# S5 layer of a two-layer network on one core: lag products in place of a chunk map, C loaded in rows of 4 KB, output blocks and strips ahead of both scans

## The chip, the core and the metric

One Trainium2 chip, one of its cores. Its engines are TensorE (PE: matmuls, and PEld: its weight loads), VectorE (DVE), ScalarE (ACT), GpSimd (POOL) and SyncE (SP), which here only issues DMAs. The metric is the device time of one execution in microseconds (us); below, "time" is that, and "span" is the time from the first to the last instruction in the profiled execution.

## The reference

A token sequence x of 256 rows and 1024 columns goes through two layers. Each layer turns a vector c into six rows of modulation, `mod = silu(c) @ w_ada + b_ada`, and applies two sub-blocks with normalisation, modulation and a gate. Layer 0 is an S5 state-space mixer and a dense SwiGLU, layer 1 is latent attention (MLA) and a mixture of experts. The change touches only the S5 mixer:

```python
# 64 groups of 16 channels, 64 complex states per group
dt = exp(log_dt);  ab = exp(a * dt);  bb = ((ab - 1) / a) * b        # complex
for t in range(256):
    h[t] = ab * h[t-1] + bb @ u[t]           # per group: 64 states <- 16 inputs
    y[t] = real(c @ h[t]) + d * u[t]         # 16 outputs <- 64 states
z = gelu(y)
gl = z @ w_glu
return gl[:, :1024] * sigmoid(gl[:, 1024:])
```

## The kernel before, in words

The order of the work on every engine is written out by hand, as one list of steps for each engine; semaphores tie the lists together. There is no scheduler.

**Blocks of eight steps.** The 256 time steps are 32 blocks of L = 8. With `j` for the block and `t` for the step in it, the output of a group is a product with the state at the end of the block before, through powers of `ab` (the tile O, `s5_out_map`, made from C by `o_base`, `o_turned` and `o_high`), plus products of the block's own inputs with the lagged maps `real(c ab^k bb)`, k = 0 to 7. The state at the end of every block comes from `state_inputs` (through the tile RTC, made from B by `r_base`, `r_turned`, `r_high`, `r_round` and `rt_copy`) and a scan over the 32 blocks on DVE (`scan`; two halves, 0 and 1, of 16 of the 32 group pairs).

**Strips and the chunk map.** `strips` multiplies O by B's tile BB and so makes all lagged maps of a group, one after the other along the columns: a strip of 8 x 16 columns on 16 partitions. A skip block (diagonal of d) is added to lag 0. `strip_copies` puts the strips into SBUF (`s_strip_a`, `s_strip_b`), and 96 small DMAs (`m_blocks`, L464) on the queues of SP, ACT and POOL shift each strip by lag i into row block i of the chunk map M (`s5_chunk_map`, 32 KB per partition, set to zero by POOL at L599). M then is, for each group, a block triangular matrix of 128 x 128, and one matmul with K = 128 per group (L849) does all lags of a block.

**PE's order at the end of the stage.** `outputs(hf)` for the two halves: a product with a zero part of M, which starts the PSUM banks (L839); the 32 products with M (L849), behind the DMAs; the 64 products with the states (L860), behind the half's scan. `turn_outputs` (DVE) turns the result, `gelus` (ACT) and `z_lo` (DVE) make its high and low part, and the GLU follows with three matmuls for each product of two float32 numbers (L661 to L663).

**Weights.** SP streams all weights through a ring of six raw tiles of 1 MB: first 20 units of `w_ada` (`ada(n)`, 16 records of L717 each; `wide(s)` copies a finished section out of PSUM and sends it by DMA into rows, `mod_rows` and `mod_columns` add the bias and turn it), then `w_glu` and the rest. ACT and DVE split each of those units into a high and a low part (`split_to`). SP's list has the copies of `m_blocks` in front of unit 4 of `w_glu`.

**C.** ACT's queue loads C with four DMAs of rows of 256 bytes (`c_nat`, L1383) after its first functions, PE turns it with eight 128 x 128 transposes (`c_rows`, L697) behind `ada(3)`, and ACT copies it out (`c_t`, L1487) before it does anything for the turned blocks.

## Time and profile before

| | us |
|---|---|
| median of 3 runs | 1051.25 |
| lowest and highest | 1046.99, 1054.61 |
| profiled execution: own time | 1051.84 |
| profiled execution: span | 1049.9 |
| busy in the span: PE, DVE, ACT, POOL | 969.5, 833.7, 644.5, 58.7 |
| first GLU matmul (L661) starts at | 148.74 |
| mean granted TensorE clock | 0.958 |

The page divides the span into 40 slices of 26.25 us and shows the busy share of each engine in tenths.
### The profile page before, as it was taken

To read this page: it belongs to the slowest core of one execution; us is meant where nothing else is said; L and a number is where in the kernel's file an instruction comes from. 1 tells how busy PE (TensorE), PEld (TensorE's weight loads), DVE (VectorE), ACT (ScalarE), POOL (GpSimd) and SP (SyncE) were. 2 spreads that over 40 slices of the span, in tenths; PEclk is the share of its full clock that TensorE was granted. 3 is DMA by queue.
4 is the path that set the end of the run, shared out by engine and by line. 5 is a ranking of instruction groups with operands and counts; after the bars stand their busy time and mean duration, and the time that the engine had idled before them with its cause. 6 is when DMAs were issued, how large, how long until landed. Compare 5 with 4: busy or idle time off the path is not lost.

```text
span 1049.9 us, 16710 instructions
## 1 busy us (share of the span) xinstructions
PE 969.5 (92%) x6370; PEld 802.5 (76%) x6371; DVE 833.7 (79%) x1056; ACT 644.5 (61%) x824; POOL 58.7 (6%) x122
## 2 busy tenths in 40 slices
PE   4468589899999999989999999999999999999995
PEld 2346268799999997867888888888888888888884
DVE  7386757658786876787678998989989898998994
ACT  3456346544344327565577867778687786867762
POOL 5000600001000000100200000000000000000000
PEclk8687689999999999999989999999999999999998
DMA  9653969569988776550469999999999999999961
GB/s 323 242 202 121 236 174 363 184 212 374 318 300 302 259 302 248 210 181 1 146 221 402 329 386 342 355 371 333 398 314 381 369 342 386 320 394 338 348 251 61
DMA packets 134209, 297.64 MB, mean 283 GB/s; under 512 B 9461, under 2 KB 40810, under 8 KB 133882
## 3 DMA queue, kind: packets, MB, share of 16 engines
q1 hardware_dynamic: 126026, 282.92, 75.4%
q0 software_dynamic: 3888, 7.96, 2.5%
q10 hardware_dynamic: 4224, 5.79, 1.9%
q8 instruction: 48, 0.79, 0.3%
q14 instruction: 23, 0.19, 0.1%
HBM read 291.06 MB, written 3.16 MB: 280 GB/s over the span
## 4 chain that ended last, share of the span: by engine, by line
PE 84%; DVE 3%; ACT 3%; SPq 1%; DMA 1%; issue 1%; DVEq 0%; ACTq 0%
PE ps L661 24%; PE ps L663 24%; PE ps L662 24%; PE ps L717 1%; DMA s_chunk_map<-s_strip_a 1%; PE ps L1231 1%; PE ps L798 1%; SPq L464 1%; PE ps L1073 1%; SPq L487 1%; PE ps L1204 1%; PE ps L1205 1%; PE ps L1182 1%; PE ps L764 1%; PE ps L849 1%
## 5 line engine op out<-in xcount | busy, mean ns | idle before, releaser
L2453 DVE TENSOR_TENSOR w_lo<-raw,w_hi 128x2048 fp32r<-128x2048 f32 x162 | 365.5, 2287 | 33.3 <-ACT w_hi L1710 33.3
L1710 ACT ACTIVATE w_hi<-raw 128x2048 fp32r<-128x2048 f32 x162 | 303.0, 1913 | 0.0
L661 PE MATMUL ps<-w_hi,xe_hi 128*128 128x512 f32 x448 | 177.4, 396 | 1.3 <-DVE xe_lo L2413 1.3
L663 PE MATMUL ps<-w_hi,xe_lo 128*128 128x512 f32 x448 | 175.3, 391 | 0.0
L662 PE MATMUL ps<-w_lo,xe_hi 128*128 128x512 f32 x448 | 174.7, 390 | 0.0
L1809 DVE TENSOR_TENSOR w_lo<-raw,w_hi 128x2048 fp32r<-128x2048 f32 (+3 forms) x59 | 131.5, 2247 | 27.1 <-ACT w_hi L1356 27.0
L1356 ACT ACTIVATE w_hi<-raw 128x2048 fp32r<-128x2048 f32 (+3 forms) x59 | 108.8, 1874 | 11.4 <-DMA raw<-in_mla_w_in 6.2
L661 PE MATMUL ps<-act_hi,w_hi 128*128 128x256 f32 x352 | 100.5, 286 | 1.9 <-DVE act_lo L1993 1.9
L663 PE MATMUL ps<-act_hi,w_lo 128*128 128x256 f32 x352 | 99.6, 283 | 0.0
L662 PE MATMUL ps<-act_lo,w_hi 128*128 128x256 f32 x352 | 99.6, 283 | 0.0
L661 PEld LDWEIGHTS ps<-w_hi,xe_hi 128*128 128x128 f32 x448 | 84.2, 188 | 18.3 <-issue 1.5
L663 PEld LDWEIGHTS ps<-w_hi,xe_lo 128*128 128x128 f32 x448 | 84.1, 188 | 17.9
L662 PEld LDWEIGHTS ps<-w_lo,xe_hi 128*128 128x128 f32 x448 | 84.2, 188 | 17.1
L661 PE MATMUL ps<-w_hi,e_hi 128*128 128x512 f32 x224 | 90.1, 402 | 0.0
L663 PE MATMUL ps<-w_hi,e_lo 128*128 128x512 f32 x224 | 87.6, 391 | 0.0
L662 PE MATMUL ps<-w_lo,e_hi 128*128 128x512 f32 x224 | 87.4, 390 | 0.0
L661 PEld LDWEIGHTS ps<-act_hi,w_hi 128*128 128x128 f32 x352 | 67.5, 192 | 4.4 <-issue 2.5
L662 PEld LDWEIGHTS ps<-act_lo,w_hi 128*128 128x128 f32 x352 | 67.5, 192 | 0.2
L663 PEld LDWEIGHTS ps<-act_hi,w_lo 128*128 128x128 f32 x352 | 67.5, 192 | 0.0
L663 PEld LDWEIGHTS ps<-w_hi,e_lo 128*128 128x128 f32 x224 | 42.0, 188 | 9.2
L717 PE MATMUL ps<-raw,c_bcast 128*32 128x256 f32 x448 | 35.9, 471 | 13.5 <-DMA raw<-in_w_ada 6.1
L662 PEld LDWEIGHTS ps<-w_lo,e_hi 128*128 128x128 f32 x224 | 42.2, 188 | 8.0
(452 smaller groups left out, 1588.9 us busy)
## 6 DMA issues: line engine op xcount, KB each, us to landing
raw<-in_moe_w_in SPq DMA_DIRECT2D x112, 1024.0 KB, 6.7
raw<-in_moe_w_out SPq DMA_DIRECT2D x56, 1024.0 KB, 8.0
raw<-in_w_ada SPq DMA_DIRECT2D x48, 1024.0 KB, 6.9
raw<-in_ffn_w_in SPq DMA_DIRECT2D x44, 512.0 KB, 6.6
raw<-in_ffn_w_out SPq DMA_DIRECT2D x11, 1024.0 KB, 7.9
raw<-in_ssm_w_glu SPq DMA_DIRECT2D x16, 512.0 KB, 11.4
raw<-in_mla_w_o SPq DMA_DIRECT2D x4, 1024.0 KB, 7.3
raw<-in_mla_w_uq SPq DMA_DIRECT2D x3, 768.0 KB, 6.4
```

Source lines behind the costliest of these rows:

```text
L464: eng.dma_start(M[GH * k:GH * (k + 1), part, c4, i:L, :, :], STRIPS[part][p0:p0 + GH, 0:L - i, :, :]).then_inc(done, 16)
L487: sp.dma_start(*part).then_inc(raw_in[slot], 16)
L661: mm(dst, st[0], mv[0], start=first, stop=False)
L662: mm(dst, st[0], mv[1], start=False, stop=False)
L663: return mm(dst, st[1], mv[0], start=False, stop=last)
L717: last = mm(PS[32 * c4:32 * c4 + 32, ada_bank(s), 0:256], CB[:, 2 * kk + k, :], RAW[:, RAW_OF_ADA[n] % RING, k * D + c4 * 256:k * D + (c4 ...
L764: last = mm(PS[:, bank + dt // 2, (dt % 2) * SEQ + tt * P:(dt % 2) * SEQ + (tt + 1) * P], X[:, tt, dt * P:(dt + 1) * P], TOK[:, tt, 0:P], ...
L798: last = mm(PS[g2 * NS:(g2 + 1) * NS, 2 * c + hf, (gi % 16) * NJ:(gi % 16 + 1) * NJ], RTC[c][:, gi, g2 * NS:(g2 + 1) * NS], U[:, g2 * GI + ...
L1356: af(HI[:, slot, 0:w], RAW[:, RAW_OF_W[v] % RING, 0:w], cp).then_inc(hi_done, 1)
L1710: af(HI[:, (V_MOE + m) % RING, :], RAW[:, (RAW_OF_W[V_MOE] + m) % RING, :], cp).then_inc(hi_done, 1)
L1809: tt_(LO[:, slot, 0:w], RAW[:, RAW_OF_W[v] % RING, 0:w], HI[:, slot, 0:w].bitcast(F32), ALU.subtract)\
L2453: tt_(LO[:, slot, :], RAW[:, (RAW_OF_W[V_MOE] + m) % RING, :], HI[:, slot, :].bitcast(F32), ALU.subtract)\
```

## The change

- B and C share one tile, `b_c_rows`: B in partitions 0 to 31, C in partitions 32 to 63, each row 4 KB. C's two DMAs stand on ACT's queue right behind B's. PE turns C with 64 matmuls (K = 32) at its start, in place of the eight transposes behind `ada(3)`.
- The chunk map is gone, and with it its zeroing, its 96 DMAs, the products that started PSUM banks with its zeros, and the 64 products with it. In its place the strips are made in four parts j, each of two column blocks `dt` of 128 channels, copied with a half mask (an even group's strip is zero in the odd group's partitions and the reverse), and `lag_products(j)` multiplies them by the inputs lag by lag: for each of the two `dt` eight lags, for each lag four matmuls on the array's diagonal tiles of 32 x 32, with 256, 224, ..., 32 columns.
- Skip blocks are made on POOL at the start.
- The lists of PE, ACT and DVE are written in a new order. `r_round` goes through the groups in natural order; `r_high_alone` is gone, so that all four quarters use ACT's turned blocks. All `o_base`, `o_high` and strips stand ahead of the scans, `turn_outputs` comes behind both. `outputs` is split into `lag_products` and `state_products`, with `ada` units 17 to 19 between them. The warming matmuls in front of the GLU (L757) are gone, and the first GLU column block takes its inputs in pairs (0, 2, 1, 3).

The core of the diff:

```diff
-    def m_blocks(eng, part, rows, done):
-        eng.wait_ge(m_zero, 8)
-        eng.wait_ge(strip_ok, 2 * part + 2)
-        for i in rows:
-            for c4 in range(4):
-                p0 = 32 * c4 + GH * (c4 % 2)
-                k = L - 1 - i
-                eng.dma_start(M[GH * k:GH * (k + 1), part, c4, i:L, :, :],
-                              STRIPS[part][p0:p0 + GH, 0:L - i, :, :]).then_inc(done, 16)
...
+            pe.wait_ge(cn_in, 32)
+            for c in range(2):
+                for h in range(GH):
+                    for x in range(2):
+                        last = mm(PS[x * NS:(x + 1) * NS, c, h * GI:(h + 1) * GI],
+                                  BCR[GI:2 * GI, c, x, h * NS:(h + 1) * NS], IDENT[GI:2 * GI, GI:2 * GI], start=True, stop=True)
+                last.then_inc(ct_ps, 1)
...
+            def strips(j):
+                pe.wait_ge(o_ok, j + 1)
+                if j:
+                    pe.wait_ge(strip_ok, 2 * j)
+                else:
+                    pe.wait_ge(const_ok, CONST["skip"])
+                for a in range(2):
+                    for c in range(2):
+                        for g2 in range(2):
+                            for c4 in range(4):
+                                g0 = 8 * j + 2 * c4
+                                half = slice(g2 * NS, (g2 + 1) * NS)
+                                mm(PS[32 * c4:32 * c4 + 32, 6 + g2, a * P:(a + 1) * P],
+                                   BB[half, c, g0:g0 + 2, :].rearrange("p g h -> p (g h)"),
+                                   O[half, c, g0 + a, 0:L, :].rearrange("p t h -> p (t h)"), start=c == 0, stop=False)
+                    for g2 in range(2):
+                        last = mm(PS[:, 6 + g2, a * P:a * P + GH], IDENT[:, :], DD[:, 4 * g2 + j, :], start=False, stop=True)
+                last.then_inc(strip_ps, 1)
...
-            def outputs(hf):
-                pe.wait_ge(s_ok, 2 * hf + 1)
-                pe.wait_ge(m_zero, 8)
-                for q in (hf, hf + 2):
-                    for c4 in range(4):
-                        mm(PS[32 * c4:32 * c4 + 32, q, :], M[0:32, 0, 0, 0, 0:2, :].rearrange("p x h -> p (x h)"),
-                           M[0:32, 0, 0, 0:4, :, :].rearrange("p t x h -> p (t x h)"), start=True, stop=False)
-                pe.wait_ge(m_in[hf], 16 * 4 * (len(M_ROWS["sp"]) + len(M_ROWS["act"])))
-                pe.wait_ge(m_pool[hf], 16 * 4 * len(M_ROWS["pool"]))
...
+            def lag_products(j):
+                pe.wait_ge(strip_ok, 2 * j + 2)
+                if j == 0:
+                    pe.wait_ge(s_ok, 1)
+                if j == 2:
+                    pe.wait_ge(wide_ok, 5)
+                    pe.wait_ge(mod_ok, 2)
+                for dt in (j, 4 + j):
+                    cols = dt % 2 * SEQ
+                    for i in range(L):
+                        for c4 in range(4):
+                            rows = slice(32 * c4, 32 * c4 + 32)
+                            mm(PS[rows, y_bank(dt // 2), cols + 32 * i:cols + SEQ], UT[rows, dt, i, :],
+                               SD[rows, dt, 0:L - i, :, :].rearrange("p t a h -> p (t a h)"),
+                               start=i == 0 and dt % 2 == 0, stop=False)
+            def state_products(hf):
                 pe.wait_ge(s_ok, 2 * hf + 2)
...
+            for i, pair in enumerate(Y_PAIRS):
+                if i < 2:
+                    wait_unit(V_GLU + i)
+                w = unit(V_GLU + pair // 2, "p (k n) -> p k n", k=4)
+                pe.wait_ge(zl_ok, 2 * i + 2)
...
-            def strip_copies(part):
-                act.wait_ge(strip_ps, part + 1)
-                if part:
-                    act.wait_ge(o_ok, 4)
-                for g2 in range(2):
-                    af(STRIPS[part][:, :, 4 * g2:4 * g2 + 4, :].rearrange("p t q h -> p q t h"),
-                       PS[:, 6 + g2, :].rearrange("p (q t h) -> p q t h", q=4, t=L), cp).then_inc(strip_ok, 1)
+            def strip_copies(j):
+                act.wait_ge(strip_ps, j + 1)
+                for a in range(2):
+                    af(SD[:, j:DT:4, :, a, :], PS[:, 6:8, a * P:(a + 1) * P].rearrange("p g (t h) -> p g t h", t=L),
+                       cp, scale=MASKA[:, a:a + 1]).then_inc(strip_ok, 1)
```

Three places show the new order. The first is ACT at its very start, down to the turned blocks (`s_rblk_turned`). Before, from the second load of B on:

```order
L1364 DMA b_rows<-in_ssm_b_im 32x2x1024
L1367 ACT_TABLE_LOAD
L1367 ACTIVATE s_small<-a_t 128x32
...
L1383 DMA c_nat<-in_ssm_c_re 128x4x64 x2
L1383 DMA c_nat<-in_ssm_c_im 128x4x64 x2
...
L1399 ACTIVATE xn_61<-xn_61,stats 128x1024 x2
L1487 ACTIVATE c_t<-ps 128x512 x2
L1406 ACTIVATE ada_wide<-ps 128x256
L1410 DMA mod_rows<-ada_wide 4x256
L1465 ACTIVATE s_rblk_turned<-s_rblk_a,s_neg_imag 128x64 x16
L1465 ACTIVATE s_rblk_turned<-s_rblk_b,s_neg_imag 128x64 x16
```

Now:

```order
L1332 DMA b_c_rows<-in_ssm_b_im 32x2x1024
L1334 DMA b_c_rows<-in_ssm_c_re 32x2x1024
L1334 DMA b_c_rows<-in_ssm_c_im 32x2x1024
L1337 ACT_TABLE_LOAD
...
L1448 ACTIVATE c_t<-ps 128x512 x2
L1427 ACTIVATE s_rblk_turned<-s_rblk_a,s_neg_imag 128x64 x16
L1427 ACTIVATE s_rblk_turned<-s_rblk_b,s_neg_imag 128x64 x16
L1453 ACTIVATE xn_60<-xn_60,stats 128x1024 x2
L1367 ACTIVATE ada_wide<-ps 128x256
L1371 DMA mod_rows<-ada_wide 4x256
L1427 ACTIVATE s_rblk_turned<-s_rblk_c,s_neg_imag 128x64 x16
```

C's loads moved ahead of the first function, and the first two turned blocks ahead of the scaling of x (`xn`) and the first `wide`.

The second place is ACT between the inputs in block order (`s_u`) and the split of the first GLU weights (`w_hi`). Before:

```order
L1508 ACTIVATE s_u<-ps 128x2x8x32 x4
L1478 ACTIVATE s_low_turned<-s_out_map,s_neg_imag 128x64 x16
...
L1478 ACTIVATE s_low_turned<-s_out_map,s_neg_imag 128x64 x16
L1449 ACTIVATE s_strip_a<-ps 128x4x8x16 x2
...
L1478 ACTIVATE s_low_turned<-s_out_map,s_neg_imag 128x64 x16
L464 DMA s_chunk_map<-s_strip_a 16x896 x4
L464 DMA s_chunk_map<-s_strip_a 16x512 x4
L1449 ACTIVATE s_strip_b<-ps 128x4x8x16 x2
```

Now (`s_r` is R8T, the decay that the scan multiplies by):

```order
L1478 ACTIVATE s_u<-ps 128x2x8x32 x4
L1408 ACTIVATE s_strips<-ps,s_half_mask 128x2x8x16 x2
L1439 ACTIVATE s_low_turned<-s_out_map,s_neg_imag 128x64 x16
L1408 ACTIVATE s_strips<-ps,s_half_mask 128x2x8x16 x2
L1483 ACTIVATE s_r_63<-s_r_col 128x32x31
L1484 ACTIVATE s_r_63<-ident 128x32
L1439 ACTIVATE s_low_turned<-s_out_map,s_neg_imag 128x64 x16
L1367 ACTIVATE ada_wide<-ps 128x256
L1371 DMA mod_rows<-ada_wide 4x256
L1408 ACTIVATE s_strips<-ps,s_half_mask 128x2x8x16 x4
```

Two of the four `o_turned` (`s_low_turned`) are done ahead of `s_u` now, the map's DMAs are gone, and the strips are copied in four parts.

The third place is PE from the state inputs (L798 before, L767 now) to the first lag products. Before:

```order
L798 MATMUL ps<-s_u,s_in_map_im 64x32 x2
L717 MATMUL ps<-raw,c_bcast 32x256 x32
L808 MATMUL ps<-s_chunk_map 128x512 x2
L812 MATMUL ps<-s_skip_blocks,ident 128x4x16 x2
L820 MATMUL ps<-s_out_map,s_bb 32x128 x64
...
L717 MATMUL ps<-raw,c_bcast 32x256 x16
L839 MATMUL ps<-s_chunk_map 32x512 x8
L849 MATMUL ps<-s_chunk_map,s_u 32x8x16 x32
L860 MATMUL ps<-s_out_map,s_state 32x8x16 x64
L839 MATMUL ps<-s_chunk_map 32x512 x8
```

Now, from the end of the third part of the strips:

```order
L686 MATMUL ps<-raw,c_bcast 32x256 x8
L784 MATMUL ps<-s_out_map,s_bb 32x128 x16
L788 MATMUL ps<-s_skip_blocks,ident 128x16 x2
L784 MATMUL ps<-s_out_map,s_bb 32x128 x16
L788 MATMUL ps<-s_skip_blocks,ident 128x16 x2
L804 MATMUL ps<-s_strips,u_t 32x256 x4
L804 MATMUL ps<-s_strips,u_t 32x224 x4
...
L804 MATMUL ps<-s_strips,u_t 32x32 x4
L686 MATMUL ps<-raw,c_bcast 32x256 x8
L804 MATMUL ps<-s_strips,u_t 32x256 x4
```

One `ada` unit (8 of L686) stands between the last strips and the part before it, and one between the lag products of parts 0 and 1; the products with the map (L849) and their zero starts (L839) are gone.

## Rows read from the trace of the kernel before

**Rows 1.** The page, 40 slices of 26.25 us: PE's busy tenths.

```profile
PE   4468589899999999989999999999999999999995
```

**Rows 2.** PE's timeline: start us, us, engine, line, operation, records [idle before <- releaser].

```profile
124.89 3.64 PE L839 MATMUL ps<-s_chunk_map 32*32 32x512 f32 x16
134.97 3.64 PE L849 MATMUL ps<-s_chunk_map,s_u 128*32 128x128 f32 x64 [6.44 <-DMA s_chunk_map<-s_strip_a]
138.54 2.40 PE L860 MATMUL ps<-s_out_map,s_state 64*32 64x128 f32 x128
140.87 1.92 PE L839 MATMUL ps<-s_chunk_map 32*32 32x512 f32 x16
...
148.74 0.48 PE L661 MATMUL ps<-w_hi,act_hi 128*128 128x512 f32 x1
```

**Rows 3.** The chain of waits of the first 240 us: start us, us, what.

```profile
82.16 4.01 PE ps L798 x130
...
88.49 6.93 PE ps L798 x64
...
121.91 13.02 DMA s_chunk_map<-s_strip_a
...
149.22 0.23 PE ps L662
```

**Rows 4.** DVE's timeline.

```profile
45.67 2.19 DVE L1930 SCALAR_TENSOR_TENSOR s_rblk_a<-s_rblk_a,a_pow,s_rblk_turned 128x128 f32<-128x128 f32 x8 [17.16 <-ACT s_rblk_turned L1465]
...
64.74 0.67 DVE L2014 TENSOR_TENSOR s_out_map<-c_t,a_pow 128x512 f32<-128x512 f32 x1
...
71.09 1.23 DVE L2036 TENSOR_TENSOR s_r<-s_turns_of,iota 128x1024 f32<-128x1024 f32 x1 [2.32 <-PE ps L750]
...
75.79 1.23 DVE L2041 SCALAR_TENSOR_TENSOR s_phase<-s_phase 128x1024 f32<-128x1024 f32 x1
...
113.44 0.69 DVE L2103 TENSOR_TENSOR s_g<-ps,s_phase 128x512 f32<-128x512 f32 x1
...
116.09 0.69 DVE L2107 TENSOR_TENSOR s_tmp<-ps,s_phase 128x512 f32<-128x512 f32 x1
...
123.81 0.68 DVE L2103 TENSOR_TENSOR s_g<-ps,s_phase 128x512 f32<-128x512 f32 x1
...
141.00 1.32 DVE L2127 STREAM_TRANSPOSE s_y<-ps 128x512 f32<-128x512 f32 x2 [6.74 <-PE ps L860]
...
142.23 2.25 DVE L1809 TENSOR_TENSOR w_lo<-raw,w_hi 128x2048 fp32r<-128x2048 f32 x1
```

**Rows 5.** PE's timeline, ahead of the state inputs.

```profile
21.40 1.93 PE L717 MATMUL ps<-raw,c_bcast 128*32 128x256 f32 x16 [2.30 <-DMA raw<-in_w_ada]
...
37.63 1.97 PE L697 MATMUL ps<-ident,c_nat 128*128 128x128 f32 x8 [14.30 <-DMA c_nat<-in_ssm_c_im]
...
75.39 4.52 PE L788 MATMUL ps<-u_t,s_shift 32*32 32x256 f32 x128 [3.34 <-ACT u_t L1499]
```

**Rows 6.** ACT's timeline.

```profile
22.40 2.19 ACT L1399 ACTIVATE xn<-xn,stats 128x1024 f32<-128x1024 f32 x2 [1.99 <-DVE stats L2058]
...
38.78 0.60 ACT L1487 ACTIVATE c_t<-ps 128x512 f32<-128x512 f32 x1 [14.19 <-PE ps L697]
...
41.70 3.94 ACT L1465 ACTIVATE s_rblk_turned<-s_rblk_a,s_neg_imag 128x64 f32<-128x64 f32 x16 [1.20 <-issue]
...
60.16 0.60 ACT L1415 ACTIVATE s_in_map_re<-ps 128x512 f32<-128x512 f32 x1 [0.32 <-PE ps L750]
...
71.58 3.76 ACT L1499 ACTIVATE u_t<-ps,mod_t 128x256 f32<-128x256 f32 x8
...
91.60 1.01 ACT L1513 ACTIVATE s_r<-s_r_col 128x992 f32<-128x992 f32 x1
```

**Rows 7.** Windows: busy us of PE, PEld, DVE, ACT, POOL; granted clock; DMA share; GB/s.

```profile
125.00:130.00 5.00, 3.53 (x16) 0.48 (x16) 4.86 (x7) 3.60 (x4) 3.33 (x7) 0.50 1.07 149
...
140.00:145.00 5.00, 4.86 (x148) 2.78 (x129) 3.49 (x3) 0.00 (x0) 0.00 (x0) 1.00 0.37 121
```

More of the change, by code:

```diff
@@ L489, in _ @@
             for r, (kind, n) in enumerate(STREAM[:RAW_OF_W[V_MOE + 2 * EUNITS]]):
-                if r == RAW_OF_W[4]:
-                    for part in range(2):
-                        m_blocks(sp, part, M_ROWS["sp"], m_in[part])
                 if r >= RING:
@@ L679, in _ @@
             tr(PS[:, 3, 0:96], AROWS[:, :, :].rearrange("a g p -> a (g p)"), IDENT[0:96, 0:96]).then_inc(rows_ps, 1)
-            for e in range(2):
-                for c4 in range(4):
-                    c0 = 64 * e + 32 * (c4 // 2)
-                    last = mm(PS[32 * c4:32 * c4 + 32, 4, 8 * e:8 * (e + 1)], ROWS[64:72, c0:c0 + 32],
-                              IDENT[64:72, 64:72], start=True, stop=True)
-            last.then_inc(b_ps, 1)
             pe.wait_ge(bn_in, 32)
@@ L817, in strips @@
                             for c4 in range(4):
-                                gi = 16 * part + 4 * gq + c4
+                                g0 = 8 * j + 2 * c4
                                 half = slice(g2 * NS, (g2 + 1) * NS)
-                                last = mm(PS[32 * c4:32 * c4 + 32, 6 + g2, gq * P:(gq + 1) * P],
-                                          BB[half, c, gi - gi % 2:gi - gi % 2 + 2, :].rearrange("p g h -> p (g h)"),
-                                          O[half, c, gi, 0:L, :].rearrange("p t h -> p (t h)"), start=False,
-                                          stop=c == 1 and gq == 3)
@@ L877, in _ @@
             mod_columns(0)
-            r_round(2)
-            r_round(3)
             ada(8)
             ada(9)
-            mod_columns(1)
             r_round(6)
@@ L885, in _ @@
             ada(10)
+            ada(11)
+            mod_columns(1)
             shuffle_inputs()
-            ada(11)
+            ada(12)
+            strips(0)
             pe.wait_ge(rt_ok, 16)
@@ L891, in _ @@
             state_inputs(1)
-            for n in range(12, 16):
+            strips(1)
+            for n in range(13, 16):
                 ada(n)
-            strips(0)
-            for n in range(16, 18):
-                ada(n)
-            strips(1)
-            for n in range(18, 20):
-                ada(n)
-            outputs(0)
-            outputs(1)
-            keep_warm(4, 7)
-            for n in range(4):
+            strips(2)
+            ada(16)
+            strips(3)
+            lag_products(0)
+            ada(17)
+            lag_products(1)
+            ada(18)
+            state_products(0)
+            ada(19)
+            lag_products(2)
+            lag_products(3)
+            state_products(1)
+            for i, pair in enumerate(Y_PAIRS):
[3 more added lines that the diff above has]
+                pe.wait_ge(zl_ok, 2 * i + 2)
+                for tt in range(TT):
+                    for kt in (2 * pair, 2 * pair + 1):
+                        last = mm3(PS[:, 2 * tt, :], [z[:, kt, tt * P:(tt + 1) * P] for z in (AH, AL)],
+                                   [x[:, kt % 4, :] for x in w], kt == 0, kt == DT - 1)
+                    if i == 3 and tt == 0:
+                        last.then_inc(glu_mm, 1)
+                if i >= 2:
+                    last.then_inc(unit_used, 1)
+            for n in range(1, 4):
                 if n >= 2:
@@ L1396, in _ @@
             norm_stats(0, XN0, JUNK0)
-            act.wait_ge(at_ok, 3)
-            for tt in range(TT):
-                af(XN0[:, tt, :], XN0[:, tt, :], cp, scale=ST[:, 8 + tt:9 + tt]).then_inc(n_tok, 1)
             def wide(s):
@@ L1486, in _ @@
                 act.wait_ge(ct_ps, c + 1)
-                af(CT[:, c, :, :].rearrange("p g h -> p (g h)"), PS[:, c, :], cp).then_inc(ct_ok, 1)
-            wide(0)
+                af(CT[:, c, :, :], PS[:, c, :].rearrange("p (h g) -> p g h", h=GH), cp).then_inc(ct_ok, 1)
             r_turned(0)
             r_turned(1)
+            act.wait_ge(at_ok, 3)
+            for tt in range(TT):
+                af(XN0[:, tt, :], XN0[:, tt, :], cp, scale=ST[:, 8 + tt:9 + tt]).then_inc(n_tok, 1)
+            wide(0)
+            r_turned(2)
             for n in range(4):
                 rt_copy(n)
+            r_turned(3)
             wide(1)
-            for n in range(4, 16):
+            for n in range(4, 12):
                 rt_copy(n)
+            o_turned(0)
+            for n in range(12, 16):
+                rt_copy(n)
+            o_turned(1)
             act.wait_ge(mod_ok, 2)
```

269 lines of the change are left out of this document (94 added, 175 removed).

## The prediction

> **What bounds the kernel now.** I read four views in this order. First the 40 slices of the page [rows 1]: TensorE (PE) is busy in eight or nine tenths of every slice from the sixth on, and in the first five, some 131 us, only in four to eight tenths. Then PE's timeline around the first GLU matmul, L661 at 148.74 us [rows 2]; from there a matmul adds 0.23 us to the chain of waits [rows 3]. So the kernel is the S5 stage, which ends at 148.74, and a long stretch in which PE is the bound: what moves the first GLU matmul moves the end by as much, and nothing that the change does behind it costs PE time (the GLU's 192 matmuls stay 192, in another order).
>
> Third, what ends last inside the S5 stage. L849, the products with the chunk map, waits 6.44 us for the map's copies [rows 2], and the chain of waits shows 13.02 us of DMA there, from 121.91 to 134.97 [rows 3]. The reader should see that this wait has two ends: the DMAs, and DVE's scan, whose second half starts at 123.81 and takes 10.4 us [rows 4], to 134.2. PE needs that second half only for its last 64 products, so the DMAs are what it stands for. Fourth, the front: PE waits 14.30 us for C (`c_nat`) [rows 5], ACT turns nothing until C is copied at 38.78 [rows 6], and DVE stands 17.16 us for the first turned block [rows 4].
>
> **The change part by part, from the front.** All times are of the profiled execution: span 1049.9, own time 1051.84, 0.6 above the median of 1051.25. PE's duration for one `ada` unit is 1.93 where the granted clock is at its lower level [rows 5], and I take half of it, 1.0, for the upper one.
>
> *C in 4 KB rows.* The two loads go onto ACT's queue right behind B, ahead of ACT's first function; their issues take what B's take, and the first activation waits for DVE anyway. What PE does with them, 64 small matmuls, the trace of before does not show. Nearest rows: the same count of small matmuls in L798, 4.01 at the faster and 6.93 at the slower clock [rows 3]. Below nothing is excluded, since the work is added. I take 4.0, at 11 us; the first `ada` unit then starts near 15, and since norm_0, behind unit 4, has its input only at 32 us (next part), this costs nothing. The copies of C on ACT are hidden behind r_base(0), whose end at some 22.3 lets ACT scale x [rows 6]; if C came later than that, r_turned would wait behind them and the gain of the next part would shrink by as much.
>
> *Turning earlier.* r_turned(0) and (1) can start at 22.3, in place of 41.70. Each is 3.94. So 30.2, then the scaling 2.19 (32.4), wide(0) with its DMA (33.4), r_turned(2) (37.4). In its shadow PE does norm_0 and the first rounds. r_turned(3) ends near 45, wide(1) at 46. Four rounds of rt_copy at 1.45 (two copies of 0.60 and a wait of 0.32, overlapped in part [rows 6]) bring it to 51.8. mod_columns(0) follows at 52.5. On DVE r_high(3), 2.19, o_base(1), six passes of 0.67 with their gaps = 3.8, and mod_rows(1), a short pass, come to 58.9; phase_table, 71.09 to 77.02 in the trace, is 5.9 [rows 4]: 64.8. mod_columns(1) stands behind phase_table on DVE now, and u_t waits for it: **u_t at 65.0, before 71.58** [rows 6]: 6.6 of the 19 us by which the turning starts earlier are left. This is the step with the most given back.
>
> *The middle.* u_t 3.76 to 68.8, the shuffle L788 4.52 [rows 5] to 73.3, one unit and strips(0) to 76.5. state_inputs is unchanged: in the trace 82.16 to 95.42, 13.3, with a gap of 2.3 between its halves and its second half at half clock [rows 3]. Bounds: 8.0 (two halves of 4.01) and 13.9 (two of 6.93). I take 13.3, the same work after the same shuffle: 89.8. strips(1) 1.5, its two copies of 512 columns (0.60 each as rt_copy [rows 6]), R8T 1.0 and a short one [rows 6], o_turned(3) 3.94 as r_turned, of the same shape: 97.3. Behind it o_high(3) (2.19), wide(2)'s row by DMA, mod_rows(2): **scan(0) at 101.2, before 113.44** [rows 4], 12.2 earlier. The DMA queues hold nothing that this chain waits for: all 96 map copies are gone from SP, ACT and POOL, and SP's weights no longer queue behind them. POOL's zeroing is gone too.
>
> *What takes the place of the map.* Removed on PE: L839's 16 rows twice, 3.64 and 1.92; L849, 3.64 and once more; the two L808 fillings; and the wait of 6.44 [rows 2]. Added: four lag_products of 64 matmuls, each 32x32 against 256 down to 32 columns, four on the array's diagonal at a time. The nearest row is L839, also 32x32 in four tiles at a time. Its 16 records are 2048 columns for each of the four: 1.92 in full clock, 0.94 ns a column, and 3.64 at half, 1.78 [rows 2, 7]. A lag_products is two blocks of 256 + 224 + ... + 32 = 1152 columns in two passes, 4608. So **4.3 us at full clock, 8.2 at half**; four of them 17.3 or 32.8. L839 at 125 us ran wholly at a granted 0.50 [rows 7], after other work, so I do not assume that such products raise the clock themselves.
>
> *The end of the stage.* lag_products(0) waits for the fifth operation of scan(0), 3.3 after its start (116.09 plus 0.69 less 113.44 [rows 4]), so at 104.5. Then on PE:
> - lag 0 and 1 at half clock, 16.4, with units 17 and 18 at 1.93: 124.8
> - state_products(0), 2.40 [rows 2], unit 19 at 1.0, wide(4)'s copy 0.5 (estimated from rt_copy's 0.60): 128.8
> - lag 2 and 3 at full clock, 8.6: 137.4; state_products(1), 2.40: 139.8.
>
> scan(1) ends at 101.2 + 20.7 = 121.9, ahead of both needs. So the first GLU matmul comes at 139.8, before 148.74: -8.9. The GLU starts with the pairs of the first half, 24 matmuls or 5.5 us. In that time DVE has a split of 2.25 and the turning of the second half, 1.32 [rows 4], and ACT and DVE some 2.5 more before the third pair: 6.1, and I add 0.8 for it. **Sum: -8.1, 1051.8 - 8.1 = 1043.7, say 1044.** Against the median it is 7 less.
>
> A rule bears on the middle term. The row shows L839 at half clock; the Trainium skill, "TensorE: Matmul & The Clock Gate", Part 1, says that the throttled state is the default and that activity releases it. By that, lag products without a pause would run at full clock throughout and the sum would be rival 1's, near 1034; the trace agrees for L849 followed by L860, and does not for L839.
>
> **Rivals.**
> 1. *All four lags at full clock*, since PE is no longer starved in this stretch: 2 x 3.9 and two units at 0.9 less, 9.6: 1034. With state_inputs at 8.0 as well, another 5.3: 1029. For it: the clock was 1.00 from 140 on [rows 7], when PE had no pause. Against it: L839. Chance 0.23.
> 2. *The middle gives nothing back to PE* (u_t, the shuffle and the copies keep their spacing but o_turned and strip copies, now between s_u and R8T on one engine, push scan(0) to 106): the stage ends 4 to 5 us later than forecast: 1048 to 1050. For it: ACT's order puts two o_turned and four strip copies around R8T. Chance 0.20.
> 3. *The other side: all four lags at half clock.* Then 104.5 + 32.8 + units and state products at half (three of 1.93, and two taken as L849's 3.64) + 0.5 = 150.9, and the GLU's first 24 matmuls at half clock cost about 3: +5, 1057. It decides if the clock is still at half when lag 2 starts, at about 129. For it: L839, the same shape of product. Against it: state_products(0) and unit 19 stand between, and in the trace the clock rose behind L849 and in L860 [rows 2, 7]. Chance 0.10.
> 4. *The four diagonal tiles do not run beside each other*: 4 x 4.3 for each lag, 52 us more, about 1095. L839's four and L788's sixteen did run beside each other (L788: 128 records of 256 columns in 4.52 [rows 5], which one after the other at 0.94 ns a column would take 30.8). But theirs share rows or columns. Chance 0.02.
>
> The forecast itself has 0.45.
>
> **The numbers.** The forecast's own range is 1039 to 1048: the bounds of state_inputs (-5.3, +0.6) and of the C matmuls, the spread of 3 in the stall at the pairs. The range that leaves out two in ten reaches from rival 1's better half to rival 3: **1031 to 1056**. About 1% (10.5 us) is what a measurement of this kernel can tell from no change. Faster by more than that, under 1040.7: rival 1, and a third of the forecast's: 0.38. Slower by over 1%, over 1061.8: rival 4, and 0.05 for rivals 2 and 3 together (1057 and 5 more): 0.07. Within it: the rest, 0.55.
>
> **What would show it.** Right: no DMA wait in front of the output products; c_t copied before 25; u_t at 65 and scan(0) near 101; the row of lag_products at 8.2 for parts 0 and 1 and 4.3 for 2 and 3; the first GLU matmul at 140. Wrong: scan(0) past 106 (rival 2), lag parts 2 and 3 at 8.2 with a granted 0.50 (rival 3), lag part 0 at 4.3 (rival 1), one part over 15 (rival 4). An error in the premise would be a GLU that starts earlier while the end does not move, with a wait for weights in front of L661.

## The result, and the profile after

The changed kernel takes **1034.44 us** (median of four, 1033.84 to 1036.35) against 1051.52 for the kernel before on the same chip: a ratio of 0.9842, with a 95% interval of 0.9813 to 0.9871. In a second comparison, on another chip, it took 1035.53 against 1052.18: 0.9842 again (0.9813 to 0.9872). The forecast was 1044, with 1031 to 1056 around it: the range holds the time and the sign is right, but the gain is 17 us where 7 to 8 were forecast. The profiled execution's span is 1032.7, 17.2 less than before. Two executions far off all others, one of the kernel before at 1314 us and one of a kernel below (C late) at 2462 us, are left out of the ratios.

The page after, PE's busy tenths and the granted clock in 40 slices, answers to [rows 1]. PE now stands at eight or nine tenths from the fourth slice on, where that held from the sixth on before:

```profile
PE   6678899899999999989999999999999999999995
...
PEclk9887999999999999999899999999999999999998
```

PE's timeline after, from the shuffle to the GLU (start us, us, engine, line, operation, records, idle before and releaser; L804 are the lag products, L819 the state products), answers to [rows 2]:

```profile
67.32 4.08 PE L757 MATMUL ps<-u_t,s_shift 32*32 32x256 f32 x128 [5.46 <-ACT u_t L1469]
...
100.15 6.44 PE L804 MATMUL ps<-s_strips,u_t 32*32 32x256 f32 x128 [3.51 <-DVE s_tmp L2036]
...
107.52 4.13 PE L804 MATMUL ps<-s_strips,u_t 32*32 32x256 f32 x128
...
112.58 2.03 PE L819 MATMUL ps<-s_out_map,s_state 64*32 64x128 f32 x128
...
116.31 4.06 PE L804 MATMUL ps<-s_strips,u_t 32*32 32x256 f32 x118 [0.52 <-issue]
121.08 4.26 PE L804 MATMUL ps<-s_strips,u_t 32*32 32x64 f32 x138 [0.70 <-issue]
125.27 1.95 PE L819 MATMUL ps<-s_out_map,s_state 64*32 64x128 f32 x118
129.09 0.43 PE L819 MATMUL ps<-s_out_map,s_state 64*32 64x128 f32 x10 [1.87 <-issue]
```

No DMA ends a wait here any more; what ends the waits is ACT (u_t), DVE (the scan), and three times "issue", a wait for nothing that the profile names. The first of the three, 0.52 ahead of lag products 2, has a plain cause all the same: these products wait by a semaphore for `wide(4)`, whose copy on ACT ends at 116.21, and PE goes on at 116.31. ACT's timeline:

```profile
115.83 0.38 ACT L1367 ACTIVATE ada_wide<-ps 128x256 f32<-128x256 f32 x1 [15.49 <-PE ps L686]
```

The other two, 0.70 and 1.87, cut groups in the middle. The first GLU matmul starts at 129.44, before at 148.74: 19.3 earlier, of which 17.2 reach the end of the span.

The chain of waits after (start us, us, what), three pieces of it:

```profile
63.51 3.76 ACT u_t L1469 x8
...
74.69 7.59 PE ps L767 x256
...
90.60 5.04 DMA mod_rows<-ada_wide
```

L767 are the state inputs. They took 13.3 from the first to the last before [rows 3], in two pieces of 4.01 and 6.93 with a gap of 2.3; now they are one piece of 7.59. The last row is a transfer of one modulation row (the row of `wide(2)`): DVE takes it in ahead of its scan, and the scan comes next. Two rows of DVE's timeline after show that:

```profile
95.66 0.41 DVE L1909 TENSOR_TENSOR mod_rows<-mod_rows,bias_rows 4x256 f32<-4x256 f32 x1 [3.13 <-DMA mod_rows<-ada_wide]
...
96.67 0.69 DVE L2032 TENSOR_TENSOR s_g<-ps,s_phase 128x512 f32<-128x512 f32 x1
```

The windows after (busy us of PE, PEld, DVE, ACT and POOL, granted clock, DMA share, GB/s) show the clock during the first lag products. PE does nothing but these from 100.15 to 106.6, and the clock goes from its lower level (1.2 GHz) to full (2.4 GHz) while they run:

```profile
95.00:100.00 5.00, 1.65 (x35) 1.16 (x15) 4.20 (x8) 2.68 (x4) 0.51 (x1) 0.50 0.89 279
100.00:105.00 5.00, 4.85 (x76) 3.44 (x80) 4.86 (x7) 0.34 (x1) 0.98 (x2) 0.51 0.04 8
105.00:110.00 5.00, 5.00 (x152) 3.60 (x147) 4.86 (x9) 0.00 (x0) 0.00 (x0) 1.00 0.22 67
```

### The profile page after: what moved, and what is told of

Same layout as the page of the kernel before. It is cut to its first block, busy times and chain, and to the rows that moved or that the text cites. A ratio compares the mean times of both kernels' runs of the same rounds, so it can differ in the third digit from the quotient of the medians.

```text
span 1032.7 us, 17590 instructions
## 1 busy us (share of the span) xinstructions
PE 975.3 (94%) x6834; PEld 815.6 (79%) x6835; DVE 826.1 (80%) x1052; ACT 652.4 (63%) x859; POOL 37.2 (4%) x87
## 4 chain that ended last, share of the span: by engine, by line
PE 86%; DVE 6%; ACT 5%; issue 1%; DMA 1%; ACTq 0%; SPq 0%; DVEq 0%
PE ps L637 25%; PE ps L639 24%; PE ps L638 24%; PE ps L804 2%; ACT s_rblk_turned L1427 1%; PE ps L1199 1%; PE ps L686 1%; PE ps L1041 1%; PE ps L767 1%; PE ps L726 1%; PE ps L1172 1%; PE ps L1173 1%; PE ps L1150 1%; PE ps L733 1%; DMA mod_rows<-ada_wide 0%
## 5 line engine op out<-in xcount | busy, mean ns | idle before, releaser
L1324 ACT ACTIVATE w_hi<-raw 128x2048 fp32r<-128x2048 f32 (+3 forms) x59 | 108.6, 1873 | 10.4 <-DMA raw<-in_mla_w_in 6.0
L1541 ACT ACTIVATE ffn_silu<-ps 128x256 f32<-128x256 f32 x22 | 8.4, 381 | 64.8 <-PE ps L639 64.8
```

The lines of the kernel that those rows point to most:

```text
L1324: af(HI[:, slot, 0:w], RAW[:, RAW_OF_W[v] % RING, 0:w], cp).then_inc(hi_done, 1)
```

## The experiments

Times are medians; "first GLU" is the start of the first GLU matmul in the profiled execution, 148.74 before and 129.44 after. It differs by 1 to 3 us between profiled executions of one kernel (a second one of the changed kernel has 131.9), so smaller differences of it mean little. Each ratio is to the kernel before on the same chip; medians of two sections can come from different chips, and their differences are less sure than the ratios.

### Which part of the change pays: C alone, and the rest with C late

The kernel before, with C's two loads behind B's and turned at PE's start, map and order as they were:

```diff
-            for c, cc in enumerate((c_re, c_im)):
-                for x in range(2):
-                    act.dma_start(CN[:, c, :, x, :], cc[x * GI:(x + 1) * GI, :, :]
-                                  .rearrange("(k g) h p -> (g h) k p", k=4)).then_inc(cn_in, 16)
...
+            for c, cc in enumerate((c_re, c_im)):
+                act.dma_start(BCR[GI:2 * GI, c, :, :], cc.rearrange("(x g) h n -> g x (h n)", x=2)).then_inc(cn_in, 16)
...
-            c_rows()
```

> The kernel before with one part of the change alone: C in rows of 4 KB right behind B and turned by 64 matmuls at the start; the chunk map, its DMAs and the old order stay. Theory A (the gain is PE at the upper clock and without a pause between the state inputs and the GLU; the map's DMAs stood in its way): C is copied by 21 us in place of 40, the turned blocks start near 26, and the front moves by some 8 to 10, scan(0) to about 104, but the wait for the map's copies in front of the products stays at 5 us or more, and lag products are not there: 1040 to 1044. Rival B (the late C alone held the kernel, the rest of the change moves nothing of its own): near the changed kernel's 1034. Rival C (what follows the front is slow enough to take the gain back): 1049 to 1052.

Measured: 1036.48, a ratio of 0.9855 (0.9822 to 0.9889); first GLU 130.82. C alone gives nearly all of the gain, as rival B had it, and not the 1040 to 1044 of theory A. Its chain of waits shows where:

```profile
58.62 3.76 ACT u_t L1494 x8
...
69.20 4.24 PE ps L796 x138
73.44 1.69 issue
75.13 3.63 PE ps L796 x117
...
102.98 14.69 DMA s_chunk_map<-s_strip_a
117.72 3.64 PE ps L847 x64
```

u_t starts 13.0 earlier than before, the state inputs (here L796) take 9.6 in place of 13.3, and the map's DMAs, whose piece of the chain is 14.69 long and was 13.02 [rows 3], come along: its product, L847, starts at 117.72 where it started at 134.97 [rows 2], 17.3 earlier. The wait for the map is as long as ever; it only begins sooner.

The other way round: the changed kernel, with C's loads in rows of 4 KB behind ACT's first functions and turned behind `ada(3)`, both as in the kernel before:

```diff
-            for n in range(5):
+            for n in range(4):
                 ada(n)
+            pe.wait_ge(cn_in, 32)
+            for c in range(2):
...
+                last.then_inc(ct_ps, 1)
+            ada(4)
```

> The changed kernel with its C loads, still in rows of 4 KB, issued where the kernel before issues them (after ScalarE's first functions) and turned behind ada(3), as before. If the place in the queue is what made C late: C is copied near 38 to 40 us, the turned blocks start 16 later, and, with nothing else to hide it, the first GLU matmul comes 10 to 14 later, 1045 to 1048. If the rows of 256 bytes made it late: C is copied before 30, and the end moves by 0 to 4, 1034 to 1038.

Measured: 1045.9, 0.9938 (0.9915 to 0.9960); first GLU 140.65. So the first GLU matmul comes at 148.7 (neither), 130.8 (C early alone), 140.7 (all but that) and 129.4 (both). The parts overlap: the new order and the lag products together are worth 8 us there when C is late (some 6.5 us of time, by the ratio) and about 1 when it is early; from each other they were not separated. Of why C was late before, this kernel tells two things. On one side, the DMAs, issued at 10.27 and 10.63 here and from 9.93 to 16.2 before (first the answer for the kernel before, then this one: count, KB each, median us from issue to landing):

```profile
c_nat<-in_ssm_c_im ACTq DMA_DIRECT2D x2, 128.0 KB, 23.4
```

```profile
b_c_rows<-in_ssm_c_im ACTq DMA_DIRECT2D x1, 256.0 KB, 8.1
```

The Trainium skill, "DMA: Bandwidth & Descriptors", Specifications, names 512 bytes as the smallest transfer at line rate; rows of 256 bytes lie below it and rows of 4 KB above. The two landing times agree with that in direction, though the two loads differ in number and size as well. On the other side, PE has no wait for C left and yet turns it only at 25.28, where its list has it:

```profile
25.28 7.04 PE L822 MATMUL ps<-ident,b_c_rows 32*64 32x32 f32 x128
```

In the kernel before PE turned C at 37.63, behind a wait of 14.30 for it [rows 5]; so the DMAs made C 12.4 later there than its place on the list, and the place 11.7 later than now. The place passes through whole: turned 11.7 later than in the changed kernel (13.60), it makes the first GLU matmul 11.2 later.

### The modulation row ahead of the scan

```diff
             o_high(3)
-            mod_rows(2)
...
             scan(0)
+            mod_rows(2)
             scan(1)
```

> The changed kernel with one step of VectorE moved: mod_rows(2), which waits 3.13 us for a row by DMA and takes 0.9, stands behind scan(0) in place of ahead of it. Theory A (scan(0)'s fifth operation releases the lag products, and from there PE sets the end without a pause): scan(0) starts at about 92.6 in place of 96.67, lag_products(0) when the last strips are done, 96.7 in place of 100.15, and the end comes 3.5 earlier: 1031. Rival D (the weights or the split of the GLU's units set the end of the stage): the stage ends where it did, 1034, with a longer wait in front of the first GLU matmuls.

Measured: 1031.99, 0.9809 (0.9778 to 0.9839); first GLU 125.21. PE's timeline:

```profile
96.24 6.43 PE L804 MATMUL ps<-s_strips,u_t 32*32 32x256 f32 x128
```

The first lag products start 3.9 earlier than in the changed kernel (100.15), with no wait for the scan, and the first GLU matmul 4.2 earlier. The row's transfer was on the path, as the chain said.

### The scan further ahead

On ACT, `wide(2)`, `o_turned(2)`, the decay and `o_turned(3)` ahead of the strip copies 1 to 3, which wait for PE's strips:

```diff
             strip_copies(0)
+            wide(2)
             o_turned(2)
-            strip_copies(1)
             af(R8T[:, :, 1:], R8C[:, :].unsqueeze(2).broadcast_to([P, GI, NJ - 1]), cp)
...
             o_turned(3)
-            wide(2)
+            strip_copies(1)
```

> The changed kernel with ScalarE's order changed between the inputs in block order and the strips: wide(2), o_turned(2), R8T and o_turned(3) ahead of the strip copies of parts 1 to 3. In the changed kernel ScalarE stands 5.24 us for the strips of part 1 there. Theory A: o_turned(3) ends near 85.5 in place of 90.3, scan(0) starts near 88.5 in place of 96.7, the strips and units leave PE no pause ahead of the lag products, so part 0 of them also runs in 4.1 in place of 6.44; first GLU matmul at 118 to 120 in place of 129.4: 1023 to 1025. Rival D (the GLU's units are not split in time, or the transfers are not): the first GLU matmul is at 122 or later with waits for w_lo in front of it, 1027 to 1032.

Measured: 1032.84, 0.9812 (0.9780 to 0.9843); first GLU 130.01. The scan came where it should, and then the time went into a wait that no step of mine had. PE's timeline:

```profile
93.49 1.82 PE L804 MATMUL ps<-s_strips,u_t 32*32 32x256 f32 x39
96.61 2.60 PE L804 MATMUL ps<-s_strips,u_t 32*32 32x128 f32 x89 [1.30 <-issue]
99.14 1.07 PE L686 MATMUL ps<-raw,c_bcast 128*32 128x256 f32 x16
100.14 1.33 PE L804 MATMUL ps<-s_strips,u_t 32*32 32x256 f32 x23
101.99 3.14 PE L804 MATMUL ps<-s_strips,u_t 32*32 32x192 f32 x105 [0.52 <-issue]
105.05 1.07 PE L686 MATMUL ps<-raw,c_bcast 128*32 128x256 f32 x16
106.05 0.42 PE L819 MATMUL ps<-s_out_map,s_state 64*32 64x128 f32 x7
107.08 1.97 PE L819 MATMUL ps<-s_out_map,s_state 64*32 64x128 f32 x121 [0.61 <-issue]
108.98 0.63 PE L686 MATMUL ps<-raw,c_bcast 128*32 128x256 f32 x7
113.01 1.49 PE L686 MATMUL ps<-raw,c_bcast 128*32 128x256 f32 x9 [3.39 <-issue]
115.01 10.11 PE L804 MATMUL ps<-s_strips,u_t 32*32 32x256 f32 x256 [0.52 <-issue]
...
129.43 0.64 PE L819 MATMUL ps<-s_out_map,s_state 64*32 64x128 f32 x10 [2.43 <-issue]
```

All but the 0.52 at 115.01, which is the wait for `wide(4)` again, cut groups in the middle, where no semaphore stands, and at a fixed distance: between the first four lie 89 + 16 + 23 = 128 records, then 105 + 16 + 7 = 128, then 121 + 7 = 128; to the last are 383, about three times that. In the changed kernel 138 + 118 = 256 lie between the 0.70 and the 1.87. With as many weight loads (the page of the changed kernel counts 6834 matmuls and 6835 loads) that is 256 instructions. That page and the page of this kernel have a DMA queue named for instructions (packets, MB, share of 16 engines):

```profile
q8 instruction: 52, 0.85, 0.3%
```

0.85 MB in 52 packets is 16 KB each. So the theory: PE runs dry of instructions, because the packet with the next 256 comes late behind weights, and after the wait of 3.39 the clock is back at its lower level, so that lag products 2 and 3 take 10.11 in place of 8.3.

The times of these packets in the traces bear out the first half. In this kernel packets of that queue land at 94.98, 100.64, 105.83, 111.68 and 128.02, and PE goes on from its five waits 1.63, 1.35, 1.25, 1.33 and 1.41 us later. In the stage up to the GLU every wait for issue that cuts a group, in all the traces of this study, ends 1.2 to 1.6 us after a packet has landed. The kernel before has three of them, the gap of 2.3 in its state inputs, one of 3.43 and one of 0.56 among its last products. PE's timeline before, the second of them:

```profile
123.03 1.93 PE L717 MATMUL ps<-raw,c_bcast 128*32 128x256 f32 x15 [3.43 <-issue]
```

Most of the packets take about 1 us whether weights move or not, so it is their start that comes late. That weights cause this is for the next runs to show.

### Holding the weights back

The same kernel, with SP holding unit 3 of `w_glu` and all that follows until the last state products:

```diff
+                if r == RAW_OF_W[3]:
+                    sp.wait_ge(y_ps, 2)
```

> The kernel with ScalarE's order changed (scan(0) ahead), and with SyncE's loads of the GLU's unit 3 and all later ones held until the state products are done. In the kernel without the hold PE stands 1.30, 0.52, 0.61, 3.39, 0.52 and 2.43 us in the lag stage, put down to issue, at places 128 weight loads apart, and the page shows packets of 16 KB on an instruction queue there. Theory I (PE waits for its own instructions, whose packets come late behind the weights that the DMA queues move): with no weights moving from the lag products of part 1 on, the four waits behind that are gone or under 0.5 each, some 6 us, the clock stays up, lag parts 2 and 3 take 8.3 in place of 10.1, and the first GLU matmul comes at 120 to 122 in place of 130: 1023 to 1026, less what the late weights cost (0 to 3 us). Rival (the waits have another cause): they stay as they are, and the time is 1033 or, with the late weights, more.

Measured: 1035.88, 0.9852 (0.9814 to 0.9889); first GLU 122.11, 7.9 earlier than without the hold. PE's timeline and one window:

```profile
110.90 8.06 PE L806 MATMUL ps<-s_strips,u_t 32*32 32x256 f32 x256 [0.52 <-issue]
...
121.75 0.43 PE L821 MATMUL ps<-s_out_map,s_state 64*32 64x128 f32 x10 [0.92 <-issue]
...
181.56 6.05 PE L735 MATMUL ps<-tok,x 128*128 128x128 f32 x32 [7.30 <-DVE tok L1938]
```

```profile
110.00:115.00 5.00, 4.48 (x137) 3.67 (x136) 0.70 (x2) 3.98 (x6) 0.00 (x0) 1.00 0.01 4
```

With the queues at 4 GB/s the wait of 3.39 is gone, and of the 6.95 us of waits at packet boundaries from the second lag products on (0.52, 0.61, 3.39, 2.43) one of 0.92 is left; the 0.52 at 110.90 is `wide(4)` as ever. So it is the instructions, and the weights make them late. How a packet and the weights share the queues no row shows.

But the 7.9 us are given back behind the GLU, where PE waits 7.30 for `tok`. The trace shows the way there. DVE first splits weights that came late and copies a column of the modulation (`mod_t`) only at 169.34; behind that copy POOL issues the transfer of the gate's row, at 170.78; it takes 4.7 to land; and DVE stands for it ahead of the product with the gate, which comes before `tok`:

```profile
175.60 2.36 DVE L2101 TENSOR_TENSOR res_tmp<-tok,gate_row 128x1024 f32<-128x1024 f32 x2 [5.37 <-issue]
```

In the changed kernel the gate's row, issued at 172.22, lands 3.7 later, just ahead of the GLU's last product on DVE (176.23), and costs nothing.

The hold alone, on the changed kernel with ACT's order as it was:

> The changed kernel with the same hold on SyncE's loads (from the GLU's unit 3 on, until the state products are done). Its lag stage has waits put down to issue of 0.52, 0.70 and 1.87. Theory I: they shrink to under 0.5 in sum and the first GLU matmul comes 2 to 3 earlier, at 126.5 to 127.5; the end 0 to 3 earlier, as the late weights cost. Rival: the waits stay, and the end is the same or later.

Measured: 1038.44, 0.9884 (0.9847 to 0.9920); first GLU 127.1, 2.4 earlier, which two executions of one kernel can differ by as well; one wait of 0.64 at a packet boundary in place of 0.70 and 1.87 (the 0.52 for `wide(4)` stays), and then 7.91 for `tok`. The hold gives no gain there: what it costs behind the GLU is more than what it gives ahead of it.

### Holding them back less

As the kernel with the scan further ahead and the weights held, but SP waits only for the first state products (`sp.wait_ge(y_ps, 1)`), some 13 us earlier.

> The scan_ahead_hold kernel, but SP holds unit 3 of the GLU's weights and all that follows only until state_products(0) is done (some 109 us there), not until state_products(1) (some 122). Theory A: the late end of that kernel is the 13 us by which the weights and x came later. Then the wait for tok at the GLU's end (7.3 us there) goes, and of the 8 us that the first GLU matmul was earlier than in scan_ahead (122.1 against 130.0) what the waits of PE for issue behind 109 us leave stays to the end: first GLU matmul at 122 to 126, time 1026 to 1030. Rival B: the weights, moving during the 256 small matmuls of lag 2 and 3, bring the long issue waits back (3.39 and 2.43 in scan_ahead): first GLU matmul near 129, time 1032 to 1034, no better than with mod_rows behind scan(0). Rival C: the wait for tok stays although the weights are in time, so that something else sets it: first GLU matmul at 122, time 1034 to 1036.

Measured: **1029.63** (1029.05 to 1030.96), 0.9797 (0.9768 to 0.9826), beside the changed kernel's 1035.53 on the same chip. It is the lowest median of this study, but it is not told apart from the kernel with the row behind the scan (1030.48 on this chip, with runs from 1028.72 to 1033.15), nor by its ratio from the scan further ahead without a hold (0.9812). PE's timeline and a window:

```profile
117.69 5.59 PE L806 MATMUL ps<-s_strips,u_t 32*32 32x64 f32 x138 [2.62 <-issue]
...
126.80 0.43 PE L821 MATMUL ps<-s_out_map,s_state 64*32 64x128 f32 x10 [1.63 <-issue]
...
180.47 3.84 PE L735 MATMUL ps<-tok,x 128*128 128x128 f32 x32 [1.16 <-DVE tok L1938]
```

```profile
115.00:120.00 5.00, 2.38 (x39) 2.01 (x37) 3.31 (x3) 3.05 (x3) 0.00 (x0) 0.70 0.91 304
```

Both theories hold in part. The wait for `tok` is back at 1.16, as in the changed kernel (1.15), so the late weights had made it. And with the weights moving again at 304 GB/s a wait for instructions of 2.62 is back too, with the clock at 0.70 around it: first GLU 127.16. The one trace shows it both ways: ahead of the release PE waits 0.24 and 0.25 at the places where it waited 0.52 and 3.39 without a hold, behind it 2.62 and 1.63. The copy of `mod_t` comes at 168.50 and the gate's row, issued at 169.94, lands 4.0 later, by the time of the GLU's last product (173.95).

### The clock of the first lag products

The changed kernel, with 14 matmuls of 128 by 128 (results unused) ahead of `lag_products(0)`, while PE would wait:

```diff
             strips(3)
+            for i in range(14):
+                mm(PS[:, 4, 384:512], IDENT[:, :], IDENT[:, :], start=False, stop=False)
             lag_products(0)
```

> The changed kernel with 14 matmuls of 128 x 128 (their results are never read) between the last strips and lag_products(0), where PE stands 3.51 us for scan(0). Theory A (the lag products are fast whenever PE came to them without a pause): part 0 takes 4.1 to 5 us in place of 6.44, the first GLU matmul comes 1.5 to 2.3 earlier, the end 1.5 to 2.3 earlier: 1032.5. Rival (the lag products' speed in part 0 is set by something of their own, as their first weight loads or scan(0) on the same PSUM banks): part 0 stays at 6.4 and the time at 1034.4.

Measured: 1035.55, 0.9849 (0.9817 to 0.9881); first GLU 132.4. PE's timeline:

```profile
97.41 6.22 PE L858 MATMUL ps<-ident 128*128 128x128 f32 x28
103.56 4.13 PE L804 MATMUL ps<-s_strips,u_t 32*32 32x256 f32 x128
```

With other work right ahead of them the first lag products take 4.13 and not 6.44: the difference is the clock. It can't be had this way, since the added matmuls themselves run at the lower level, take 6.22, and end 2.7 behind the operation of the scan that PE had waited for (100.88 here): what part 0 gains, its late start takes back.

### The front of the changed kernel

The changed kernel starts u_t 4.9 later than the kernel with C alone. Here `mod_columns(1)` comes ahead of `phase_table` on DVE and two units earlier on PE, and `o_turned(1)` comes behind u_t on ACT:

```diff
             mod_rows(1)
+            mod_columns(1)
             dve.wait_ge(const_ok, CONST["iota"])
             phase_table()
-            mod_columns(1)
...
-            o_turned(1)
             act.wait_ge(mod_ok, 2)
...
+            o_turned(1)
             act.wait_ge(ang_ok, 3)
```

> The changed kernel with its front put in another order: mod_columns(1) ahead of two units of ada on PE and ahead of phase_table on VectorE, and o_turned(1) behind u_t on ScalarE. The kernel before with early C alone has u_t at 58.6, the changed kernel at 63.5. If the end follows the front one to one: u_t at 59, the state inputs 2.5 earlier, scan(0) 2.5 earlier, 1031.5 to 1032. If o_turned(3) and the copies behind it set scan(0) whatever the front does: scan(0) where it was, 1034.

Measured: 1038.33 with a wide spread (1033.17 to 1044.29), 0.9884 (0.9827 to 0.9941); first GLU 131.3. u_t starts 3.6 earlier, at 59.90, but ACT then has `o_turned(1)` and the sines in front of `s_u`, which gains 0.8. A wait for instructions of 1.59 in `strips(0)` comes in, and the state inputs behind it run at the lower clock for a part: 10.1 where they took 7.59. The scan starts at 97.47, where it was 96.67, as the second theory had it. ACT's list is full at that place, and a step that is moved there displaces another.

### The same chip for three of them

The changed kernel, C alone, and the row behind the scan, five rounds each on one chip.

> The changed kernel unaltered, as the yardstick for the two runs beside it on one chip: near 1034.4.

> The kernel with mod_rows(2) behind scan(0), beside the changed kernel on one chip. Theory A: its first GLU matmul was 4.2 us earlier and it ended 4.4 earlier in span, so it stays 2 to 4.5 us below the changed kernel in time as well. Rival B: the difference of the medians before (1031.99 against 1034.44, on two chips) was between chips: within 1 us.

> The kernel before with only C's loads and its turning changed, beside the changed kernel on one chip. Theory A: C's part is nearly all of the gain, and the lag products with their new order add 1 to 3 us: 1035.5 to 1037.5 with the changed kernel at 1034.4. Rival B: they add nothing: within 1 us. Rival C: they add 4 us or more.

Measured: 1035.53 for the changed kernel, 1030.48 with the row behind the scan (0.9796, 0.9767 to 0.9825), 1035.40 for C alone (0.9843, 0.9812 to 0.9875). The row is worth 5.0 us here, and 2.5 by the medians on two chips above. And once C is early, the lag products and the new order add nothing that can be measured. In C alone's second trace the wait for the map is 9.39:

```profile
116.30 3.64 PE L847 MATMUL ps<-s_chunk_map,s_u 128*32 128x128 f32 x64 [9.39 <-DMA s_chunk_map<-s_strip_a]
```

The change does remove that wait, and puts others in its place: u_t 4.9 later than with C alone, a scan that waits for `wide(2)`'s row and so starts 1.4 later (96.67 against 95.30), and lag products partly at the lower clock. Waits for instructions are in both kernels: 2.6 us behind the changed kernel's lag products, 1.69 in the state inputs of C alone, and there 4.52 more ahead of the wait for the map, where they cost nothing.

## Why the prediction was right in sign and wrong in size

Right, step by step: no DMA stands in front of the output products; C is copied at 17.28 and 20.69, ahead of the forecast's 25, although its 64 matmuls took 7.04 and began only at 13.60, after 2.95 for the DMA (the forecast was 4.0 from 11 on; that it costs nothing held, since norm_0 has its input only at 32.49); u_t at 63.51 against 65.0; lag products 2 and 3 at 8.3 together against 8.6. PE's wait among the pairs, 0.66 against 0.8, agrees by luck: it stands ahead of the second pair, for a split on DVE, and not ahead of the third. What the first GLU matmul gains arrives at the end, all but 2 us.

**The term that failed first is the state inputs, 13.3 where 7.59 was measured.** I wrote "the same work after the same shuffle". The work was the same. The 13.3 was not a property of it: 4.01 at the full clock, a gap of 2.3 that is a wait for instructions, and 6.93 at the lower clock [rows 3]. Neither the gap nor the clock belonged to the matmuls: C alone has a gap of 1.69 there and the full clock on both sides of it, the changed kernel no gap at all. The bound of 8.0, which stood beside it, was the better value. With u_t's 1.5 and small differences between them, the state inputs end at 82.28 and not at 89.8, 7.5 us earlier. Of that 3.0 is given back before the scan, which starts 4.5 earlier than forecast. ACT's steps take 0.5 of it: from the end of the state inputs to the end of the last `o_turned` are 8.0 us, where 7.5 were forecast. The other 2.5 are the row of `wide(2)`, of which the sum had only "by DMA": from there to the scan are 6.4 us in place of 3.9, since the transfer alone takes 5.04. So little of rival 2, which put the delay on ACT's order, came true; the row did, as its run shows.

**The second is the clock of lag products 0 and 1.** Forecast 8.2 each at 1.2 GHz, measured 6.44 and 4.13, and the units behind them ran at the full clock too. From the start of the first lag products to that of the last two, 24.3 were forecast (104.5 to 128.8) and 16.2 measured, with the 0.52 for `wide(4)` in it, which the forecast had at 0.5: 8.1 less. I took L839 at a granted 0.50 [rows 7] for the nearest row. But L839 ran for 3.64 and stopped for 6.44 [rows 2], and these ran on: the row was the right shape in the wrong company. The Trainium skill's rule ("TensorE: Matmul & The Clock Gate", Part 1), that activity releases the throttle, stood in the prediction; the windows agree, with 0.51 from 100 to 105 and 1.00 from 105 to 110 while PE ran on. Rival 1 followed it, and that its 1034 is the time measured is in part luck: not all lag products ran at full clock, the state inputs gave another part, and the row and the waits for instructions took 2.5 and 2.6 back.

**The third is what was not in the sum:** the waits for instructions inside the lag and state products, 0.70 and 1.87. The trace before had three such waits, 2.32, 3.43 and 0.56; the first, between the halves of the state inputs, I took into the sum as part of the work, and no term stands for the others.

So the first GLU matmul comes 10.4 earlier than forecast: 4.4 up to the start of the first lag products, 8.1 from there to lag products 2, less 2.1 behind, where the waits for instructions are 2.6.

**And the attribution was wrong.** I read the wait for the map as what ends the stage [rows 2, 3], gave early C no more than the 6.6 at u_t, and did not price C alone. The two runs with C alone come within what the runs can tell of the whole change, with the map's wait still there at 7.53 and 9.39. The map's DMAs follow the strips, the strips follow C: an earlier start moved the whole train, wait and all.

## What to carry to other kernels

A duration from a trace is a price only together with its clock and its gaps: split it into pieces at either level of the clock, look for "issue" between them, and ask which of these come along with the work. A long wait in front of a product says what ends last there, not what removing it is worth: first ask what its releaser waits for, since an earlier start of the chain may give the same without any new work. Where a change has two halves, time each alone, and where a stream of weights runs beside many small matmuls, look at what it does to the instructions before filling PE's list with more of them.

## What the runs showed of the hardware

- **Instructions come by DMA in packets of 16 KB, and weights delay them.** PE stood up to 3.39 us with the scan ahead and 4.52 with C alone, mostly at distances of 128 matmul records or a multiple, and went on 1.2 to 1.6 us after a packet had landed; with the weights held the longest wait from the second lag products on was 0.92. The Trainium skill, "Runtime: NRT & Kernel Launch", Instruction fetch mechanics, has blocks of 16 KiB and 256 instructions and calls the cost of a boundary mostly hidden. The size agrees with these traces; hidden it is not always here, where 256 small instructions last about 4 us (a part of the lag products, 4.13) and weight transfers of 1 MB land 7 to 8 us after their issue (medians of the changed kernel's page).
- **Such a wait can cost twice.** Behind 3.39 us the clock was back at its lower level, and lag products 2 and 3 took 10.11 where they take 8.06 without. Behind 1.69 in C alone and 1.87 in the changed kernel it stayed at 1.00.
- **Four diagonal tiles do run beside each other:** a part's 64 matmuls took 4.13 at the full clock, against the 4.3 that the forecast worked out from L839's four.
